# Diffusion backbone step in split FP32: second pair of up-projection tiles at the first FFN's norm, weight split moved ahead of the first convolution, another PSUM slot for whole down tiles

**Profile.** The page is one execution under the profiler, slowest core; times in us unless marked ns, Lnnn a source line. Parts: engine busy times, 40 slices in busy tenths (PEclk is TensorE's granted clock), DMA queues, the critical chain, the costliest instruction groups (busy, mean ns, idle before and its releaser), DMA issues.

```text
span 2004.0 us, 31367 instructions
## 1 busy us (share of the span) xinstructions
PE 1928.7 (96%) x12797; PEld 1813.6 (91%) x12797; DVE 1029.6 (51%) x1807; ACT 701.2 (35%) x903; POOL 204.1 (10%) x172
## 2 busy tenths in 40 slices
PE   7989999989999999999999999999999999999998
PEld 5768987759999999998999999998898999999997
DVE  4315446475653556568543343436367564465646
ACT  4324234344431333335322222224344332233333
POOL 4101001400000000141000000011330000000031
PEclk8989999999999999999999999999999999999998
DMA  9842202752213222244232321326642222323143
GB/s 281 317 166 66 83 27 92 262 193 64 76 53 98 68 84 57 80 142 154 69 100 70 100 63 61 112 74 215 221 108 62 83 60 66 105 63 84 36 138 116
DMA packets 270926, 218.87 MB, mean 109 GB/s; under 512 B 7995, under 2 KB 260659, under 8 KB 265203
## 3 DMA queue, kind: packets, MB, share of 16 engines
q1 hardware_dynamic: 261619, 198.96, 33.1%
q10 hardware_dynamic: 7504, 10.74, 1.6%
q0 software_dynamic: 1712, 7.88, 1.1%
HBM read 202.34 MB, written 11.01 MB: 106 GB/s over the span
## 4 chain that ended last, share of the span: by engine, by line
PE 84%; DVE 8%; ACT 2%; issue 2%; DMA 2%; POOL 2%; SPq 0%; DVEq 0%; ACTq 0%; POOLq 0%
PE PJ L1962 48%; PE PJ L1973 10%; PE PJ L2127 8%; PE PJ L2089 2%; PE AT L2299 1%; PE AT L2283 1%; PE AT L1941 1%; DVE uT L1271 1%; PE PJ L2421 1%; PE PJ L1983 1%; PE AT L1983 1%; DMA hT<-in_ada_w 1%; DVE diag L1258 1%; PE AT L2296 1%; PE AT L2234 1%
## 5 line engine op out<-in xcount | busy, mean ns | idle before, releaser
L1962 PE MATMUL PJ<-h_both,w_high 128*128 128x320 f32 x3680 | 696.8, 311 | 7.5 <-DVE sq L1749 4.6
L1962 PEld LDWEIGHTS PJ<-h_both,w_high 128*128 128x128 f32 x3680 | 581.1, 189 | 10.9 <-issue 9.9
L1749 DVE SCALAR_TENSOR_TENSOR sq<-PJ,cols,sq 128x127 f32<-128x127 f32 x516 | 193.5, 430 | 251.8 <-ACT sq L1147 239.3
L1962 PE MATMUL PJ<-h_both,w_low 128*128 128x320 f32 x1312 | 300.0, 310 | 0.0
L804 ACT ACTIVATE w_high<-ring 128x2048 fp32r<-128x2048 f32 (+1 forms) x92 | 163.5, 1778 | 176.5 <-PE PJ L1962 103.2
L1334 DVE TENSOR_TENSOR w_low<-ring,w_high 128x2048 fp32r<-128x2048 f32 (+1 forms) x92 | 196.2, 2133 | 47.9 <-ACT w_high L804 47.9
L1962 PEld LDWEIGHTS PJ<-h_both,w_low 128*128 128x128 f32 x1312 | 220.5, 189 | 0.0
L593 POOL TENSOR_TENSOR sqsum<-sqsum,sq 128x320 f32<-128x320 f32 x56 | 106.6, 1903 | 990.0 <-issue 829.8
L2127 PE MATMUL PJ<-w_high,h_both 128*128 128x256 f32 x960 | 177.1, 285 | 0.0
L2127 PEld LDWEIGHTS PJ<-w_high,h_both 128*128 128x128 f32 x960 | 151.4, 193 | 8.2 <-issue 8.2
L1147 ACT ACTIVATE sq<-PJ,cols 128x640 f32<-128x640 f32 x86 | 76.2, 886 | 184.7 <-PE PJ L1962 97.9
(11 more groups left out here) (287 smaller groups left out, 3032.5 us busy)
## 6 DMA issues: line engine op xcount, KB each, us to landing
ring<-in_ffn_w_up SPq DMA_DIRECT2D x88, 512.0 KB, 5.0
hT<-in_ada_w SPq DMA_DIRECT2D x30, 1024.0 KB, 5.0
ring<-in_ret_w_in SPq DMA_DIRECT2D x24, 1024.0 KB, 7.5
ring<-in_ffn_w_down SPq DMA_DIRECT2D x56, 384.0 KB, 4.1
ring<-in_ret_w_out SPq DMA_DIRECT2D x14, 1024.0 KB, 5.6
ring<-in_ml_w_in SPq DMA_DIRECT2D x12, 1024.0 KB, 9.5
turn<-in_ada_w SPq DMA_DIRECT2D x10, 1024.0 KB, 7.6
ring<-in_ffn_w_down SPq DMA_DIRECT2D x32, 320.0 KB, 3.6
```

Of the source, the lines that this page charges most:

```text
L1749: ins = v.scalar_tensor_tensor(o, z, scalar, o, ALU.mult, ALU.add)
L1962: ins = pe.matmul(PJ[:, s, b, 0:HALF], w[:, at + k * step:at + k * step + P], x[:, k, b * HALF:(b + 1) * HALF], start=(k == 0 and n == 0), ...
```

**Starting point.**

- time, median of 3: 2005.91 us (2005.73 to 2006.41)
- the profiled execution: 2005.79 us
- its span in the profile: 2004.0 us
- TensorE matmul busy: 1928.7 us (96%)
- VectorE busy: 1029.6 us (51%)
- ScalarE busy: 701.2 us (35%)
- GpSimd busy: 204.1 us (10%)
- mean granted TensorE clock: 0.983
- DMA: 109 GB/s mean

**Reference program.**

```python
def conv_ffn(u, w_up, conv_w, conv_b, w_down, grid):
    h = u @ w_up                                   # 1024 -> 2 * 2816
    h = dwconv3(h, conv_w, conv_b)                 # over tokens, rows of 64 for the latent ones
    g, up = jnp.split(h, 2, axis=-1)
    return (jax.nn.gelu(g, approximate=True) * up) @ w_down

def trunk(...):
    for i in range(DEPTH):                         # 2
        u = rmsnorm(x, norm_gain[i, 0]) * (1 + sc1) + sh1
        y = mlstm_mixer(u, ...) if i == 0 else retention_mixer(u, ...)
        x = x + g1 * rmsnorm(y, norm_gain[i, 1])
        u = rmsnorm(x, norm_gain[i, 2]) * (1 + sc2) + sh2
        f = conv_ffn(u, ffn_w_up[i], ffn_conv[i], ffn_conv_b[i], ffn_w_down[i], grid)
        x = x + g2 * rmsnorm(f, norm_gain[i, 3])
```

**Modification.**

- Layer 0's `lead_pair` gets `more` too. The second pair's product stands there behind the first pair's second half, not between its halves, and waits for the fourth set of modulation sums to be read out of AT. The ordinary unit for it is gone. ScalarE and VectorE take the second pair from `lead_more` in both layers (`led`).
- In the first `up_pair` of each layer (`early`) ScalarE's copy and VectorE's subtraction for the third pair's weights come before the first convolution instead of behind the second tile's.
- In the second down-projection of each layer the skipped turn of the PSUM slots moves from ahead of the whole tile to ahead of the first half tile of the second token half (n = KT + 1). The whole tile takes slot 0 instead of 1, and that first half tile takes the free bank of the slot just used, without waiting for it.
- The matmul of the x statistics (`x_stat_first`) moves from k = 5 to k = 10 in that down tile of layer 0.

```diff
-            def high_weights(s, wide=UNIT):
+            def high_weights(s, wide=UNIT, back=0):
 
                 a.wait_ge(ring_full[s], landed[s].add(2) * 16)
-                a.wait_ge(made[s], outs[s].now())
+                a.wait_ge(made[s], outs[s].now(back))
...
-                def up_pair(t, tile, s_in, led=False):
+                def up_pair(t, tile, s_in, led=False, early=False):
+                    if early:
+                        high_weights(s_in, back=-2)
                     for b in range(2):
                         if led:
                             a.wait_ge(made[s_in], outs[s_in].add())
-                            taps_done = lead_taps, 1
+                            taps_done = lead_taps, 2 * layer + 1
...
-                        else:
+                        elif not early:
                             high_weights(s_in)
...
                     if kind == "up":
-                        led = int(layer == 1 and first == 0)
+                        led = int(first == 0)
                         if led:
-                            up_pair(0, 0, 0)
+                            up_pair(0, 0, 0, early=True)
                             up_pair(1, 1, 1, True)
...
                         gap = 2 * layer + 1
-                        down_tile(0)
+                        outs[0].add()
                         high_weights(0, DOWN_WIDE)
                         for n in range(1, DOWN_HALF):
                             j = n % 2
+                            if n == KT + 1:
+                                free[pjn.n % 2].add()
+                                pjn.add()
                             s = down_tile(j)
...
-                def up_pair(t, tile, slot, led=False):
+                def up_pair(t, tile, slot, led=False, early=False):
+                    if early:
+                        low_weights(slot)
                     taps(t, 0, led)
                     v.wait_ge(*taps(t, 1, led))
                     v.wait_ge(gelu_ready, gen.add())
                     v.tensor_tensor(conv[:, 1, :], conv[:, 0, :], conv[:, 1, :], ALU.mult).then_inc(prod_ready, 1)
-                    low_weights(slot)
+                    if not early:
+                        low_weights(slot)
...
-                            s = pj(0)
-                            v.memset(wait_here[:, :], 0.0).then_inc(pj_free[s], 1)
+                            v.wait_ge(made[0], outs[0].add())
                             low_weights(0, DOWN_WIDE)
                             for n in range(1, DOWN_HALF):
                                 j = n % 2
+                                if n == KT + 1:
+                                    v.memset(wait_here[:, :], 0.0).then_inc(pj_free[pjn.n % 2], 1)
+                                    pjn.add()
                                 s = pj(j)
...
-                if more:
+                def more_first():
+
                     pe.wait_ge(l_split[1], splits[1].add())
                     for m in range(2):
                         lead_tile(0, m, range(KT), lead_more[m][:, 0, :], w_high[1], more, ats, step)
+
+                if more and gap > 0:
+                    more_first()
                 for k in range(KT):
                     pe.wait_ge(ul_ready, u_count(gap, 1, k))
...
                 if more:
+                    if gap == 0:
+
+                        pe.wait_ge(mod_ready, P_GAP + 1)
+                        more_first()
                     for m in range(2):
                         lead_tile(1, m, range(KT), lead_more[m][:, 1, :], w_high[1], more, ats, step).then_inc(made[1], 1)
...
-                              lambda k: gap_step(k) if k >= GAP_EARLY else None, lambda: ada_turn(P_GAP))
+                              lambda k: gap_step(k) if k >= GAP_EARLY else None, lambda: ada_turn(P_GAP), more=w_low[1])
...
-                        free[pjn.n % 2].add()
-                        pjn.add()
                         whole = pj_slot()
...
-                                if gap < 3 and n == KT + 5 and k == 5:
+                                if gap < 3 and n == KT + 5 and k == 10:
                                     x_stat_first(gap)
...
-                            half_tile(w_high[j], w_low[j], HALVES[1], 0, P, act_high, act_low, pj_slot(), b, before
+                            if n == KT + 1:
+
+                                free[pjn.n % 2].add()
+                                slot = 1 - pjn.n % 2
+                                free[slot].add()
+                                pjn.add(2)
+                            else:
+                                slot = pj_slot()
+                            half_tile(w_high[j], w_low[j], HALVES[1], 0, P, act_high, act_low, slot, b, before
                                       ).then_inc(made[j], 1)
                         continue
...
                     elif first == 0:
-                        if layer == 0:
-                            ffn_unit(1)
                         begun = 1
```

More of the change, by code:

```diff
@@ L286, in hybrid_step @@
         EVACS_BEFORE_ML = 3
-        EVACS_BEFORE_RET = EVACS_BEFORE_ML + 9 * GROUPS[0] + (OUT0_FULL + 2 * OUT0_HALF + KT + DOWN_HALF) // 2 + FT - 1
+        EVACS_BEFORE_RET = EVACS_BEFORE_ML + 9 * GROUPS[0] + (OUT0_FULL + 2 * OUT0_HALF + KT + DOWN_HALF) // 2 + FT - 2
         PARTS = [(0, 0), (0, 16), (0, 32), (1, 0), (1, 16), (1, 32)]
@@ L1752, in taps @@
                     ins.then_inc(done, 1)
-                    return (done, b + 1) if led else (done, free[s].add())
-                def up_pair(t, tile, slot, led=False):
+                    return (done, 2 * layer + b + 1) if led else (done, free[s].add())
+                def up_pair(t, tile, slot, led=False, early=False):
+                    if early:
+                        low_weights(slot)
                     taps(t, 0, led)
```

**Outcome.** The kernel needs nearly the same time, 0.39% less.

The changed kernel takes 1998.71 us (median of 7 runs, 1995.4 to 2000.32) against 2005.91 us (median of 7). The ratio of the two is 0.9961, with a 95% interval from 0.9951 to 0.9971: it is faster by 5.8 to 9.8 us. The profiled execution took 1995.4 us, with a span of 1993.5 us.

What follows compares the result with a forecast made beforehand. TensorE was taken to set the pace, so holes closed and opened in it, with the slow clock behind each, were summed: 6.3 + 7.0 - 3.0 + 1.0 = 11.3 us faster, giving 1994.5 us, range 1989 to 2000.5.

Steps and rivals of the forecast that it cites:

- Layer 0's second pair: Start of layer 0's FFN: own banks for the second pair remove a 4.6 us wait and its slow clock, 6.3 us gained.
- The whole down tile: Second half of both down-projections: slot waits go, 1.5 us weight waits return per layer; about 3.5 us each, 7.0 us gained.
- The later statistics product: Layer 0's down-projection: issuing the statistics product later gives about 1 us.
- Layer 1's early split: Start of layer 1's FFN: 2.9 us weight wait goes, 6 us wait before fourth pair comes; with slow clock 3 us lost.

**Why the prediction was right in direction, and where its sum was off.**

The forecast was 1994.5 us, 11.3 us faster; measured were 1998.7 us, 7.2 us faster. The main cause of the gain is that TensorE no longer waits for the convolution's taps to free a PSUM slot: once ahead of the second pair of layer 0, and once in each layer ahead of the whole down tile. The stages that hold these three waits became shorter by 6.37, 3.65 and 4.42 us. The second pair alone, put into the kernel before, made it 6.2 us faster, and the change of the down-projection's slot alone 5.2 us (both by the ratio of the times). Less the 4.7 us that layer 1's early weight split costs, these make 6.7 us, close to the 7.2 us measured. Of the 14.4 us gained in these stages 8.5 us were lost again in two others (one is what follows the whole tile in layer 1): 4.7 us by layer 1's early weight split and 3.8 us by the late release of the skipped slot turn.

- **Layer 0's second pair, forecast 6.3 us, measured 6.4.** The forecast was the wait of 4.6 us and 1.7 us of slow clock, taken from a window behind another wait (0.64 over 4.7 us); behind this one the granted clock was 0.66 over 5 us, 1.7 us too. The stage went from 372.44 to 366.07 us, and no wait of TensorE is left in it. That the third pair's weights would be ready was true too, but the early split had no part in it: without it the stage is 366.07 us as well, as TensorE comes to the third pair 14.1 us after the first.
- **The whole down tile, forecast 7.0 us for both layers, measured 8.1.** The two waits of 3.7 us went, and the two waits of 1.5 us for low weights that were foreseen came. The forecast took off some slow clock behind these; the granted clock there was 1.00 both times, so more was kept. In layer 1 more slow clock went than the 1.7 us assumed: behind the old wait the granted clock was 0.50 over 5 us, and the stage took 16.78 us against 16.01 in layer 0, with a wait of the same 3.7 us.
- **The late release of the skipped turn: missing from the forecast, and the largest fault of its sum.** The forecast treated the move of the skipped turn as bookkeeping. But a turn is skipped by VectorE writing a dummy and counting up the semaphore, and this now stood behind the reciprocal of the post-norm, so TensorE waited 2.0 us in each layer for a slot whose data had been read long before. In layer 1 the stage behind the whole tile grew from 78.19 to 81.99 us, and with the dummy moved ahead of the statistics it was 78.19 again. Of these 3.8 us 1.5 are a slow clock that the profile of the changed kernel shows behind the wait and two others with the same wait don't (80.45 us both). In layer 0 the wait itself cost nothing: the stage is 99.5 us before the change, after it and with the release moved. In a fourth profile the clock fell behind it (0.66 over 5 us), and the stage took 100.2 us.
- **The later statistics product, forecast 1 us, not seen.** TensorE's 1.9 us wait for it went. But the stage in layer 0 stayed at 99.5 us whether TensorE waited there for the statistics, for the dummy, or, with the release moved, only for low weights. TensorE's waits on these add up to 4.6 or 4.7 us in all three. So a hole closed in TensorE opened beside the old one. What ends that stage seems to be a chain outside TensorE: late in it (880 to 902 us of the changed kernel) the profile's chain that ended last runs through VectorE, ScalarE and GpSimd alone. No run changed a link of that chain, so this cause is read from the trace and not shown by a run. The forecast had booked a wait at its face value there.
- **Layer 1's early split, forecast a loss of 3 us, measured 4.7.** The mechanism was in the main the one forecast: work put ahead of the first convolution moves the whole chain of ScalarE and VectorE, which at the start of the FFN is what TensorE waits for. The forecast moved the chain by the 1.9 us copy alone. In the trace the first taps start 3.7 us later than before, since VectorE's subtraction of 2.3 us now stands ahead of them too and since the copy waits for both tiles of the pair, where the first tap had waited for one. The pair then took 1.3 us less from its first taps to its last step, because the subtraction was gone from its end. So the slot came free 2.4 us later, at 1544.1 us in the trace after, which is 1558.7 us on the clock of the trace before (the stage begins 14.6 us earlier), against 1558.2 forecast; that 1.9 came so near to 2.4 is in part luck. The larger error was in the slow clock: 1.7 us were assumed, from behind a wait of 3.7 us, and behind the 6.6 us wait the granted clock was 0.50 for 5 us and 0.93 for 5 more, 2.5 + 0.35 = 2.85 us. With the early split taken out of layer 1 the stage is 377.87 us instead of 382.66, and the kernel takes 1993.84 us.

The faults partly offset each other: the whole tile gave 1.1 us more than forecast, while the release (3.8), the statistics (1.0) and the early split (1.7) gave less. That the time fell inside the stated range, with the release's 3.8 us not in the sum at all, is in part luck. The stages together give -5.9 us, and the interval of the measured ratio is 5.8 to 9.8 us faster. Without the slow clock behind the dummy's wait, 1.5 us in this one profile, they would give -7.4 us by our estimate. The profiled executions differ by 10.5 us, but 3.5 us of it lie ahead of the first touched instruction. Over six profiles of kernels that do the same work there, that stretch took 444.4 to 451.0 us, with waits on loads of the modulation weights and slow clocks that differ from one to the next. The mixer of layer 1 took 579.7 us in two profiles and 580.6 to 580.9 in four; what makes this difference was not looked for. Neither belongs to the change.

The Trainium skill, page "TensorE: Matmul & The Clock Gate", in its part on the HAM clock gate, says that the number of slow matmuls at the start of a kernel varies from run to run, since the monitor's phase is not tied to the kernel. This case's traces show the same variation behind a wait: with the same wait of 2.0 us at the same place in layer 1, the clock behind it was 0.66 in one profile and 1.00 in two others.

**What to carry to other kernels.**

Where the busiest engine has few waits, each can be priced from the trace: its length and the slow clock behind it, read at that wait. Two waits of the same 3.7 us had granted clocks of 0.66 and 0.50 over the 5 us behind them. The sum holds only where nothing else ends the stage. Work moved ahead on a helper engine is free only if that engine isn't the one waited for at that moment: a weight split moved ahead of a convolution bought nothing where TensorE had 14 us of other work, and cost 4.7 us where TensorE already waited for the helper's chain. When a turn of a ring of buffers is skipped by a dummy release, follow the release to its place in the helper's program and see what it stands behind.

**What the runs showed of the hardware that was not expected.**

Short waits of TensorE lead to a slow clock only sometimes. The wait of 2.0 us for the dummy release in layer 1 stood in three profiles, of the changed kernel, of the slot change alone, and of the changed kernel without layer 1's early split. These are the 5 us behind it in each:

```profile
1941.90:1946.90 5.00, 4.79 (x22) 4.83 (x23) 4.71 (x10) 0.47 (x1) 1.76 (x1) 0.66 0.42 116
```

```profile
1951.50:1956.50 5.00, 4.80 (x33) 4.83 (x34) 4.72 (x10) 0.47 (x1) 1.76 (x1) 1.00 0.41 119
```

```profile
1945.10:1950.10 5.00, 4.81 (x33) 4.84 (x34) 4.71 (x10) 0.47 (x1) 1.76 (x1) 1.00 0.44 119
```

There are 22 matmuls in one and 33 in the two others, with the other engines' work nearly equal. The stage took 81.99 us with the slow clock and 80.45 us without. In layer 0 the same wait stands in the same three profiles, and there the clock fell in one too, that without layer 1's early split:

```profile
874.30:879.30 5.00, 4.94 (x23) 4.97 (x24) 3.50 (x6) 2.13 (x3) 2.96 (x2) 0.66 0.15 43
```

That makes two of six such waits. One profile prices such a wait in layer 1 at either 2.3 us or 3.8 us, and two kernels should be compared by several profiles or by their times before a difference of 1.5 us is put down to the change.
